# Expert weights fetched as halves of both experts of a pair, and half of the embedding's projection moved ahead of the ranks

## The chip, the core and the metric

One Trainium2 chip, and of it one core. The metric is the device time of one execution in microseconds (us). All weights and activations are float32. A matmul over 512 columns is issued as two instructions in this type, so the number of matmul instructions in the rows is twice that of the calls in the code.

## The reference

A trunk of two layers over 256 tokens of 1024 features. Each layer does, in this order:

- an attention part: RMSNorm, one input projection, eight heads of dilated attention and eight of sparse attention, and an output projection that is added to x;
- a routed feed-forward part. The normalised tokens go through a router (4 groups, 4 experts each, the best group and its two best experts). Each expert computes `silu(tok @ w_gate) * (tok @ w_up)`, weighted by the gate, times `w_down`; w_gate and w_up are 1024 x 512, w_down is 512 x 1024. The sum is added to x;
- a gated per-layer embedding: `tanh`-based gate from `rms_norm(x) @ w_ple_gate` (1024 x 1024), times `p @ w_ple_proj` (256 x 1024), added to x.

After the second layer comes a final RMSNorm. In numbers of this change: there are 16 experts a layer, each has three matrices of 2 MB, and the embedding's projection `p @ w_ple_proj` does not depend on x at all.

## The kernel before

Every engine has its own program, written out by hand; semaphores order them. SyncE issues nearly all weight DMAs in one fixed order from one queue. A layer's weights are 60 pieces of at most 2 MB (16 KB a partition): ten for attention, six for each of eight pairs of experts, two for the embedding's gate. A piece goes to one of nine slots of that size (six in `ring`, two in `work`, one in `costs`; the table `SLOT_OF`). `load_piece` (L386) waits until TensorE has finished with the piece that had the slot before (the semaphore `piece_used` counts finished pieces) and issues the DMA. `arrived(i)` in TensorE's program waits for a piece to land.

Experts are done in pairs. The 64 places of one expert fill the lower half of TensorE's columns and the 64 of the other the upper half, so that two matmuls, one for each expert, run beside each other. For pair j the order on TensorE (`pair`, L781) is: 16 calls for the gate (8 k, 2 experts; L797), 16 for up (L797), the gather of the next pair's tokens (`gather`, L752), the transposes of the activation (L772), from pair 4 on the scatter of the last pair's result (L761), and down (L836, two halves of 512 output columns, 4 f and 2 experts each). The pieces of a pair are gate of expert 0, gate of expert 1, up 0, up 1, down 0, down 1. As both experts are needed for the first k, gate, up and down each wait for two whole pieces, and both pieces are released with the last k (for down with the last f of the second half).

Ahead of the pairs stands the routing. TensorE computes the router's logits (L730, L735), VectorE finds each token's group and experts (L1405 to L1437), TensorE counts ranks with four small matmuls (L741, L742, L745), VectorE makes places and the pick matrix of pair 0 (L1453, L1463), TensorE gathers the tokens of pair 0 (L752) and starts the gate of pair 0.

After pair 7 come the last scatter, and then the embedding. Its projection is four groups (`embed(n)`, L884: two calls each; n = 2 x tile + half), each in a PSUM bank of its own. Between them x is transposed (L894) and the gate's four groups are computed (`ple_gate`, L903). The order is embed 0, transpose, embed 1, transpose, embed 2, gate 0, gate 1, embed 3, gate 2, gate 3. ScalarE makes the tanh of each gate group (L1104), VectorE multiplies it with the projection's bank (L1631) and adds it to x (L1634). The projection's weights are issued by ScalarE at the end of attention (L1033).

Of the kernel before, what the change touches and what calls it, by code (L numbers as in the profile page):

```python
# [14 lines left out]
P = 128  # L15
# [139 lines left out]
class Chain:  # L155
# [23 lines left out]
    th_ready=PAIRS, act_ready=PAIRS, act_turned=PAIRS, actT_ready=PAIRS, pick_turned=PAIRS - STORED,  # L179
    pickT_ready=PAIRS - STORED, down_half=PAIRS, y_act=PAIRS, y_dve=PAIRS, scattered=4 * (PAIRS - STORED),  # L180
    added=4 * (PAIRS - STORED), weighted=1, dest_ready=1, y_stored=16 * STORED, yg_in0=32, yg_in1=32, yg_added=4,
    nx_sq=2, nx_half=1, nx_ms=2, nx_rstd=2, nx_xn=2, nx_xn_dve=1, nx_turned=3, nx_hT_dve=3, nx_hT_act=4, ple_q=4, ple_z=2, ple_th=4,
    ple_x=4)
# [6 lines left out]
def build_trunk(nc, x_in, small_in, parts_in, table_in, fgain_in, w_in, w_out, w_ck1, w_cv1,  # L190
# [3 lines left out]
    with ctx:  # L194
# [114 lines left out]
        assert cut[0] >= over_from + 3 * D  # L309
        ple_w = take(2 * D).rearrange("p (k n) -> p k n", k=2)  # L310
        late = take(2 * SLOT).rearrange("p (s n) -> p s n", s=2)
        fetched = xn
# [18 lines left out]
        def sem(name):  # L331
# [14 lines left out]
            xg_ready th_ready act_ready act_turned actT_ready pick_turned pickT_ready y_act y_dve  # L346
            scattered added down_half weighted dest_ready y_stored yg_in0 yg_in1 yg_added
            nx_sq nx_half nx_ms nx_rstd nx_xn nx_xn_dve nx_turned nx_hT_dve nx_hT_act
            ple_q ple_z ple_th ple_x padded fin_half fin_sum fin_rstd fin_x fin_dve fin_act""".split()
        s = {n: sem("l_" + n) for n in names}  # L350
# [7 lines left out]
        def piece_src(l, i):  # L358

            cols = {P_KCV: (KC, 512), P_QB: (QB, 512), P_KVW: (KW, N_IN - KW), P_QA: (QA, 512),  # L360
                    P_KA: (KA, 512), P_VA: (VA, 512)}
            if i in cols:
                c, n = cols[i]
                return w_in[l, :, KT * c:KT * (c + n)]
            if i in (P_CK1, P_CV1):
                return (w_ck1 if i == P_CK1 else w_cv1)[l]
            if i in (P_WO0, P_WO1):
                return w_out[l, i - P_WO0]
            if i >= P_PG:
                return w_pg[l, i - P_PG]  # L370
            j, k = divmod(i - ATT_PIECES, PAIR_PIECES)
            return (w_eg, w_eu, w_ed)[k // 2][l, 2 * j + k % 2]

# [42 lines left out]

        PLE_BANKS = (5, 6, 4, 7)
        nsq = nx[:, 0:4]
# [35 lines left out]
        def pe_layer(pe, l):  # L454
# [282 lines left out]
            m.then_inc(s["routed"], 1)  # L737

            pe.wait_ge(s["rank_in"], cum(l, "rank_in", 1))
            lt = tab[:, C_LT:C_LT + P]  # L740
            mm(ps[:, 5, 0:TT * NE], lt, member[:].rearrange("p t n -> p (t n)"), start=True, stop=False)  # L741
            mm(ps[:, 5, NE:2 * NE], ones, member[:, 0, :], start=False, stop=True).then_inc(s["ranked"], 1)  # L742

# [37 lines left out]
            def pair(j):  # L781
# [6 lines left out]
                for b, k0 in ((0, E_GATE), (1, E_UP)):  # L788
                    i = ATT_PIECES + PAIR_PIECES * j + k0
                    arrived(i)  # L790
                    arrived(i + 1)
                    w2 = [slot8(i), slot8(i + 1)]
                    for k in range(KT):
                        if b == 0 and k in (0, KT // 2):
                            pe.wait_ge(s["xg_ready"], cum(l, "xg_ready", 2 * j + (2 if k else 1)))
                        for a in range(2):
                            m = mm(ps[a * CAP:(a + 1) * CAP, b, :], xg[:, k, a * CAP:(a + 1) * CAP],  # L797
                                   w2[a][:, k, :], start=(k == 0), stop=(k == KT - 1))
                            if k == KT - 1:
                                m.then_inc(piece_used, 1)  # L800

# [54 lines left out]
            with pe.If(pe.value_load(most_i[0:1, 0:1], min_val=0, max_val=SEQ) > CAP):  # L856
# [8 lines left out]
                with pe.Fori(0, NG * EPG * FT) as q:  # L865
                    pe.wait_ge(over[l]["over_ld"], 48 * q + 48)
                    for b, w in ((0, ow_gate), (1, ow_up)):
# [9 lines left out]
                pe.wait_ge(over[l]["over_x"], NG * EPG * FT + 1)  # L877

            pe.wait_ge(s["ple_in"], cum(l, "ple_in", 16))
            def embed(n):  # L880

                t, half = n // 2, n % 2
                for k in range(2):
                    m = mm(ps[:, PLE_BANKS[n], :], pT[:, k, t * P:(t + 1) * P],  # L884
                           ple_w[:, k, half * 512:(half + 1) * 512], start=(k == 0), stop=(k == 1))
                m.then_inc(s["ple_q"], 1)

# [28 lines left out]
            ple_gate(1)  # L916
            embed(3)
            ple_gate(2)
# [9 lines left out]
        def act_layer(act, l):  # L928
# [127 lines left out]
            act.wait_ge(s["eexp_in"], cum(l, "eexp_in", 1))  # L1056
            A(ex[:], ex[:], ACT.Exp).then_inc(s["eexp"], 1)

            for j in range(PAIRS):
# [9 lines left out]
                act.wait_ge(s["down_half"], cum(l, "down_half", j + 1))  # L1069
                if 1 <= j <= STORED:  # L1070
# [8 lines left out]
            with act.If(act.value_load(most_i[0:1, 0:1], min_val=0, max_val=SEQ) > CAP):  # L1079
                with act.Fori(0, NG * EPG) as e:  # L1080
                    for f in range(FT):

                        act.wait_ge(over[l]["over_x"], FT * e + f + 1)
                        for dst, w in ((ow_gate, w_eg), (ow_up, w_eu)):
                            act.dma_start(dst, w[l, e].rearrange("p (k n) -> p k n", n=DE)[:, :, f * P:(f + 1) * P]
                                          ).then_inc(over[l]["over_ld"], 16)
                        act.dma_start(ow_down, w_ed[l, e, :, f * D:(f + 1) * D]).then_inc(over[l]["over_ld"], 16)
                        act.wait_ge(over[l]["over_g"], 2 * FT * e + 2 * f + 1)
                        A(o_th, ps[:, 0, 0:SEQ], ACT.Tanh, scale=0.5).then_inc(over[l]["over_t"], 1)
# [112 lines left out]
        def dve_layer(dve, l, c):  # L1202
# [233 lines left out]
            for t in range(TT):  # L1436
# [16 lines left out]
            do(V.scalar_tensor_tensor(out=slot_of[:],  # L1453
                                      in0=ps[:, 5, 0:2 * NE].rearrange("p (t n) -> p t n", t=TT),
                                      scalar=1.0, in1=member[:], op0=ALU.add, op1=ALU.mult))
# [171 lines left out]
            for n in range(4):  # L1627
                t, half = n // 2, n % 2
                dve.wait_ge(s["ple_th"], cum(l, "ple_th", n + 1))
                dve.wait_ge(s["ple_q"], cum(l, "ple_q", n + 1))  # L1630
# [142 lines left out]
```

## Time and profile before

| what | value |
|---|---|
| median of 3 runs | 889.7 us (889.48 to 892.03) |
| time of the profiled execution | 891.8 us |
| its span, first to last instruction | 889.6 us |
| TensorE busy (matmuls) | 839.2 us, 94% |
| VectorE, ScalarE, GpSimd busy | 272.8, 147.8, 26.1 us |
| moved by DMA | 262.09 MB, mean 295 GB/s |

The profiled execution is one run; its span leaves out 2.2 us of its time that lie outside the first and last instruction. The 40 slices of the page are 22.2 us each: slices 9 to 18 hold the pairs of the first layer, 29 to 37 those of the second.

### The profile page before, as it was taken

The numbers are of one execution on the slowest core, as the hardware profiler recorded it, in microseconds if no ns is written. First come the engines' busy times: TensorE is split into PE (matmuls) and PEld (weight loads), VectorE is DVE, ScalarE is ACT, GpSimd is POOL, SyncE is SP. The second block draws the span as 40 slices with busy tenths as digits, with TensorE's granted clock in tenths as the row PEclk, the third lists the DMA queues.
The fourth block names the chain that finished last, engine by engine and source line by source line (L and its number), as shares of the span: only waits on it lengthen the run. The fifth ranks groups of instructions, "written<-read, shape, count | busy, mean of one in ns | idle before, by whom it ended". The sixth has DMA issues, their size and how long they took to land.

```text
span 889.6 us, 10206 instructions
## 1 busy us (share of the span) xinstructions
PE 839.2 (94%) x4164; PEld 465.6 (52%) x4164; DVE 272.8 (31%) x864; ACT 147.8 (17%) x400; POOL 26.1 (3%) x33
## 2 busy tenths in 40 slices
PE   5999999889999999999999999997999999999996
PEld 4887574454444434434488856645444344424342
DVE  2411482232121233232241118604211123313234
ACT  2010382200000000001211007702000000000010
POOL 2000000000000010000020000000000000100000
PEclk9999999979999999999999999997999999999998
DMA  9895205729999999999335822084699999999701
GB/s 380 347 360 200 103 1 227 271 74 424 429 430 425 428 423 427 427 428 422 111 145 203 339 95 95 13 336 172 262 423 430 427 425 430 423 427 428 328 1 47
DMA packets 21200, 262.09 MB, mean 295 GB/s; under 512 B 3005, under 2 KB 3005, under 8 KB 5536
## 3 DMA queue, kind: packets, MB, share of 16 engines
q1 hardware_dynamic: 18848, 254.72, 69.3%
q10 hardware_dynamic: 1152, 5.24, 1.5%
q0 software_dynamic: 1152, 1.46, 0.5%
q8 instruction: 34, 0.56, 0.3%
q14 instruction: 14, 0.11, 0.0%
HBM read 259.95 MB, written 4.19 MB: 297 GB/s over the span
## 4 chain that ended last, share of the span: by engine, by line
PE 77%; DMA 14%; DVE 4%; issue 3%; ACT 1%; POOL 0%; POOLq 0%; DVEq 0%; ACTq 0%
PE ps L797 19%; PE ps L503 12%; DMA ring<-w_expert_up_dram 10%; PE ps L836 9%; PE ps L699 6%; PE ps L752 6%; PE ps L510 5%; PE ps L903 5%; DMA costs<-w_expert_up_dram 4%; PE ps L761 3%; PE ps L634 2%; PE ps L643 1%; PE ps L884 1%; PE ps L525 1%; PE ps L633 1%
## 5 line engine op out<-in xcount | busy, mean ns | idle before, releaser
L797 PE MATMUL ps<-ring,work 128*64 128x512 f32 x736 | 197.8, 598 | 7.7 <-DMA ring<-w_expert_up_dram 7.7
L797 PEld LDWEIGHTS ps<-ring,work 128*64 128x64 f32 x736 | 65.0, 138 | 107.8 <-issue 107.6
L503 PE MATMUL ps<-hT,ring 128*128 128x256 f32 x464 | 102.9, 384 | 1.2 <-DVE hT L1220 1.2
L503 PEld LDWEIGHTS ps<-hT,ring 128*128 128x128 f32 x464 | 89.1, 193 | 14.5 <-issue 2.4
L836 PE MATMUL ps<-ring,work 128*64 128x512 f32 x288 | 70.9, 595 | 0.0
L752 PEld LDWEIGHTS ps<-work,hT 128*128 128x128 f32 x512 | 64.4, 206 | 12.3 <-issue 12.3
L797 PE MATMUL ps<-costs,work 128*64 128x512 f32 x160 | 70.4, 593 | 0.0
L752 PE MATMUL ps<-work,hT 128*128 128x128 f32 x512 | 68.0, 293 | 0.7 <-DVE work L1463 0.7
L797 PE MATMUL ps<-work 128*64 128x512 f32 x128 | 56.0, 592 | 1.9 <-DMA costs<-w_expert_up_dram 1.9
L699 PE MATMUL ps<-ring,hT 128*128 128x512 f32 x128 | 56.3, 596 | 1.4 <-ACT hT L1013 1.4
L836 PE MATMUL ps<-work 128*64 128x512 f32 x224 | 56.7, 595 | 0.0
L903 PE MATMUL ps<-ring,hT 128*128 128x512 f32 x128 | 55.8, 592 | 0.0
L1002 ACT ACTIVATE work<-work 128x128 f32<-128x128 f32 x96 | 42.5, 446 | 23.8 <-DVE work L1300 23.7
L510 PE MATMUL ps<-ring,hT 128*128 128x128 f32 (+2 forms) x192 | 44.2, 388 | 0.0
L836 PEld LDWEIGHTS ps<-ring,work 128*64 128x64 f32 x288 | 21.9, 137 | 41.5 <-issue 41.0
L1561 DVE TENSOR_TENSOR work<-work,ps 128x512 f32<-128x512 f32 x16 | 11.0, 691 | 101.2 <-PE ps L797 101.2
L1572 DVE COPY work<-ps 128x512 f32<-128x512 f32 x16 | 11.1, 693 | 99.3 <-PE ps L836 99.3
L903 PEld LDWEIGHTS ps<-ring,hT 128*128 128x128 f32 x128 | 24.3, 190 | 30.1 <-issue 30.1
L699 PEld LDWEIGHTS ps<-ring,hT 128*128 128x128 f32 x128 | 23.9, 190 | 29.7 <-issue 27.7
L761 PE MATMUL ps<-work 128*128 128x512 f32 x80 | 36.9, 600 | 1.4 <-ACT work L1063 1.4
L1061 ACT ACTIVATE work<-ps 128x512 f32<-128x512 f32 x16 | 9.6, 599 | 166.6 <-PE ps L797 166.6
L1063 ACT ACTIVATE work<-ps 128x512 f32<-128x512 f32 x16 | 9.6, 598 | 163.6 <-PE ps L772 163.6
(208 smaller groups left out, 804.8 us busy)
## 6 DMA issues: line engine op xcount, KB each, us to landing
ring<-w_expert_up_dram SPq DMA_DIRECT2D x24, 2048.0 KB, 24.3
ring<-w_expert_gate_dram SPq DMA_DIRECT2D x22, 2048.0 KB, 23.2
ring<-w_expert_down_dram SPq DMA_DIRECT2D x18, 2048.0 KB, 30.0
work<-w_expert_down_dram SPq DMA_DIRECT2D x14, 2048.0 KB, 24.3
ring<-w_in_dram SPq DMA_DIRECT2D x10, 2048.0 KB, 11.8
costs<-w_expert_gate_dram SPq DMA_DIRECT2D x6, 2048.0 KB, 28.9
ring<-w_out_dram SPq DMA_DIRECT2D x4, 2048.0 KB, 8.7
work<-w_expert_gate_dram SPq DMA_DIRECT2D x4, 2048.0 KB, 19.8
```

The source lines that it names most:

```text
L503: m = mm(ps[:, bank, c:c + SEQ], w[:, k, col:col + P], hT[:, k, :], start=(k == 0), stop=(k == KT - 1))
L510: m = mm(ps[:, bank, c:c + n], hT[:, k, t * P:(t + 1) * P], w[:, k, col:col + n], start=(k == 0), stop=(k == KT - 1))
L634: mm(ps[:, b, P:3 * P], q[:, P:SEQ], k[:, :], start=True, stop=True).then_inc(s["score"], 1)
L699: m = mm(ps[:, 4 + 2 * t + half, :], hT[:, k, t * P:(t + 1) * P], slot8(P_WO0 + half)[:, k, :], start=(k == 0), stop=(k == KT - 1))
L752: m = mm(ps[:, 2 + k // 4, (k % 4) * P:(k % 4 + 1) * P], rows[:, t, k * P:(k + 1) * P], pick[:, t, :], start=(t == 0), stop=(t == 1))
L761: mm(ps[:, SCATTER_BANKS[n], :], pickT[:, t, :], y[:, half * 512:(half + 1) * 512], start=True, stop=True).then_inc(s["scattered"], 1)
L797: m = mm(ps[a * CAP:(a + 1) * CAP, b, :], xg[:, k, a * CAP:(a + 1) * CAP], w2[a][:, k, :], start=(k == 0), stop=(k == KT - 1))
L836: m = mm(ps[a * CAP:(a + 1) * CAP, 5 + half, :], actT[:, f, a * CAP:(a + 1) * CAP], w2[a][:, f, half * 512:(half + 1) * 512], start=(f == ...
L903: m = mm(ps[:, n, :], hT[:, k, t * P:(t + 1) * P], w[:, k, :], start=(k == 0), stop=(k == KT - 1))
L1002: A(pr[:, j % BUF_W, c:c + n], cost[:, j % BUF_S, c:c + n], ACT.Exp, scale=-1.0, bias=low[:, j, t:t + 1], accum_out=den[:, j, t:t + 1]).th ...
L1561: V.tensor_tensor(act_in, a1, ps[:, 1, :], ALU.mult).then_inc(s["act_ready"], 1)
L1572: V.tensor_copy(y[:, 512:1024], ps[:, 6, :]).then_inc(s["y_dve"], 1)
```

## The change

Two things are changed.

The expert pieces are laid out anew in memory. A gate or up piece now holds, of both experts of the pair, the rows of k 0 to 3 (first piece) or k 4 to 7 (second piece). A down piece holds, of both experts, output columns 0 to 511 or 512 to 1023. The size of a piece, the number of pieces, their slots and the order of issue stay. TensorE waits for the first piece at k = 0 and for the second at k = 4, and releases each behind its last use; the same with the two halves of down. The semaphore `down_half` goes, as the release of the first down piece tells the same.

The embedding's groups 0 and 2 (the first half of the columns of both tiles) are computed behind the router's logits, ahead of the wait for `rank_in`. They go to banks 5 and 7; the ranks move from bank 5 to bank 4. ScalarE copies both banks to `kept`, the part of the projection's weights that is no longer needed, behind its two exponentials and ahead of pair 0. TensorE waits for the copies ahead of the down of pair 0. At the end of the layer groups 1 and 3 are left: transpose, embed 1, transpose, embed 3, gate 0, gate 1, gate 2, gate 3. VectorE reads groups 0 and 2 from `kept`.

```diff
-        PLE_BANKS = (5, 6, 4, 7)
+        PLE_BANKS = (5, 6, 7, 7)
@@ TensorE, behind the logits
+            pe.wait_ge(s["ple_in"], cum(l, "ple_in", 16))
+            embed(0)
+            embed(2)
+
             pe.wait_ge(s["rank_in"], cum(l, "rank_in", 1))
             lt = tab[:, C_LT:C_LT + P]
-            mm(ps[:, 5, 0:TT * NE], lt, member[:]...
-            mm(ps[:, 5, NE:2 * NE], ones, member[:, 0, :], ...
+            mm(ps[:, 4, 0:TT * NE], lt, member[:]...
+            mm(ps[:, 4, NE:2 * NE], ones, member[:, 0, :], ...
@@ TensorE, gate and up of a pair
-                    arrived(i)
-                    arrived(i + 1)
-                    w2 = [slot8(i), slot8(i + 1)]
                     for k in range(KT):
+                        part, kp = divmod(k, KT // 2)
+                        if kp == 0:
+                            arrived(i + part)
+                            w2 = home(l, i + part).rearrange("p (a k n) -> p a k n", a=2, n=DE)
                         if b == 0 and k in (0, KT // 2):
                             pe.wait_ge(s["xg_ready"], cum(l, "xg_ready", 2 * j + (2 if k else 1)))
                         for a in range(2):
                             m = mm(ps[a * CAP:(a + 1) * CAP, b, :], xg[:, k, a * CAP:(a + 1) * CAP],
-                                   w2[a][:, k, :], start=(k == 0), stop=(k == KT - 1))
-                            if k == KT - 1:
-                                m.then_inc(piece_used, 1)
+                                   w2[:, a, kp, :], start=(k == 0), stop=(k == KT - 1))
+                        if kp == KT // 2 - 1:
+                            m.then_inc(piece_used, 1)
@@ TensorE, down
                 else:
                     pe.wait_ge(s["route_done"], cum(l, "route_done", 1))
+                    pe.wait_ge(s["ple_kept"], cum(l, "ple_kept", 2))
-                arrived(i)
-                arrived(i + 1)
-                w2 = [slot(i, D), slot(i + 1, D)]
                 for half in range(2):
+                    arrived(i + half)
+                    w2 = home(l, i + half).rearrange("p (a f n) -> p a f n", a=2, n=512)
                     for f in range(FT):
                         for a in range(2):
                             m = mm(...,
-                                   w2[a][:, f, half * 512:(half + 1) * 512],
-                                   start=(f == 0), stop=(f == FT - 1))
-                            if f == FT - 1 and half == 1:
-                                m.then_inc(piece_used, 1)
-                    if half == 0:
-                        m.then_inc(s["down_half"], 1)
+                                   w2[:, a, f, :], start=(f == 0), stop=(f == FT - 1))
+                    m.then_inc(piece_used, 1)
@@ TensorE, the embedding
-            embed(0)
             turn_x(0)
             embed(1)
             turn_x(1)
-            embed(2)
+            embed(3)
             turned_in(2)
             arrived(P_PG)
             ple_gate(0)
             arrived(P_PG + 1)
             ple_gate(1)
-            embed(3)
             ple_gate(2)
@@ ScalarE, behind the exponentials
+            act.wait_ge(s["ple_q"], cum(l, "ple_q", 2))
+            for t in range(TT):
+                A(kept[:, t, :], ps[:, PLE_BANKS[2 * t], :], ACT.Copy).then_inc(s["ple_kept"], 1)
@@ VectorE, the embedding
                 do(V.scalar_tensor_tensor(out=pv[:, n % 2, :], in0=pth[:, n % 2, :], scalar=1.0,
-                                          in1=ps[:, PLE_BANKS[n], :], op0=ALU.add, op1=ALU.mult))
+                                          in1=ps[:, PLE_BANKS[n], :] if half else kept[:, t, :],
+                                          op0=ALU.add, op1=ALU.mult))
@@ host, layout of the weights
+    def row_halves(a):
+        a = A(a).reshape(DEPTH, PAIRS, 2, 2, KT // 2, P, DE)
+        return a.transpose(0, 1, 3, 5, 2, 4, 6).reshape(DEPTH, PAIRS, 2, P, -1)
+
+    def column_halves(a):
+        a = A(a).reshape(DEPTH, PAIRS, 2, FT, P, 2, 512)
+        return a.transpose(0, 1, 5, 4, 2, 3, 6).reshape(DEPTH, PAIRS, 2, P, -1)
```

The branch for experts with more than 64 tokens is adapted to the new layout; its instructions do not run with these inputs.

## Rows read from the trace of the kernel before

**Rows 1.** The page, 40 slices: granted clock in tenths; GB/s moved.
```profile
PEclk9999999979999999999999999997999999999998
GB/s 380 347 360 200 103 1 227 271 74 424 429 430 425 428 423 427 427 428 422 111 145 203 339 95 95 13 336 172 262 423 430 427 425 430 423 427 428 328 1 47
```

**Rows 2.** Busy time by stretch: stretch, its length, each engine, clock, DMA share, GB/s.
```profile
195.85:406.50 210.65, 205.22 (x1035) 89.24 (x1031) 52.00 (x114) 16.29 (x29) 4.68 (x4) 1.00 1.00 424
629.74:841.00 211.26, 205.71 (x1032) 89.05 (x1030) 52.01 (x114) 16.29 (x29) 4.55 (x4) 0.99 1.00 421
```

**Rows 3.** TensorE's timeline at L797: start, length, work; in brackets the idle time before.
```profile
297.71 0.65 PE L797 MATMUL ps<-ring,work 128*64 128x512 f32 x2 [1.82 <-DMA ring<-w_expert_up_dram]
327.56 0.61 PE L797 MATMUL ps<-work 128*64 128x512 f32 x1 [0.99 <-DMA costs<-w_expert_up_dram]
357.80 0.65 PE L797 MATMUL ps<-ring,work 128*64 128x512 f32 x2 [1.42 <-DMA ring<-w_expert_up_dram]
387.16 1.08 PE L797 MATMUL ps<-ring,work 128*64 128x512 f32 x4 [0.52 <-DMA ring<-w_expert_up_dram]
...
731.65 0.65 PE L797 MATMUL ps<-ring,work 128*64 128x512 f32 x2 [1.87 <-DMA ring<-w_expert_up_dram]
761.38 0.61 PE L797 MATMUL ps<-work 128*64 128x512 f32 x1 [0.88 <-DMA costs<-w_expert_up_dram]
792.33 1.12 PE L797 MATMUL ps<-ring,work 128*64 128x512 f32 x2 [2.12 <-DMA ring<-w_expert_up_dram]
```

**Rows 4.** Chain of waits, in order of time, the pairs: start, length, what.
```profile
349.52 6.89 PE ps L797 x32
356.41 30.61 DMA ring<-w_expert_up_dram
387.16 7.09 PE ps L797 x32
...
792.33 8.75 PE ps L797 x32
...
815.97 13.73 PE ps L797 x64
```

**Rows 5.** SyncE's timeline, weight DMAs issued; then the time to landing of the first.
```profile
195.85 0.33 SPq L386 DMA_DIRECT2D ring<-w_expert_up_dram  x1
...
DMA to landing us min/median/max: 8.1/8.1/8.1
```

**Rows 6.** Chain of waits, the embedding of the first layer.
```profile
410.14 1.72 PE ps L884 x4
```

**Rows 7.** TensorE's timeline, the routing of the first and of the second layer.
```profile
173.85 0.64 PE L730 MATMUL ps<-xn,small 128*32 128x256 f32 x8
176.19 0.62 PE L735 MATMUL ps<-tab,work 128*128 128x20 f32 x4 [0.56 <-DVE work L1399]
179.87 0.63 PE L741 MATMUL ps<-work,tab 128*128 128x32 f32 x2 [3.06 <-DVE work L1437]
182.13 6.68 PE L752 MATMUL ps<-work,hT 128*128 128x128 f32 x32 [0.37 <-DVE work L1463]
...
616.38 6.32 PE L752 MATMUL ps<-work,hT 128*128 128x128 f32 x32 [0.37 <-DVE work L1463]
```

**Rows 8.** Chain of waits, a gather of 32 matmuls in pair 5.
```profile
334.64 3.77 PE ps L752 x32
```

**Rows 9.** Busy time by stretch, around the low clock (columns as in rows 2).
```profile
173.00:176.80 3.80, 2.48 (x24) 1.28 (x24) 1.57 (x5) 3.06 (x6) 0.54 (x1) 1.00 0.91 293
177.91:188.15 10.24, 7.91 (x36) 7.83 (x37) 5.16 (x33) 0.38 (x2) 0.00 (x0) 0.50 0.12 50
```

**Rows 10.** VectorE's and ScalarE's timelines, routing.
```profile
181.01 0.19 DVE L1453 SCALAR_TENSOR_TENSOR work<-ps,work 128x32 f32<-128x32 f32 x1 [0.45 <-PE ps L742]
...
195.90 0.60 ACT L1061 ACTIVATE work<-ps 128x512 f32<-128x512 f32 x1 [15.36 <-PE ps L797]
```

More of the change, by code:

```diff
@@ L310, in build_trunk @@
         ple_w = take(2 * D).rearrange("p (k n) -> p k n", k=2)
+        kept = ple_w[:, :, 0:512]
         late = take(2 * SLOT).rearrange("p (s n) -> p s n", s=2)
@@ L346, in build_trunk @@
             xg_ready th_ready act_ready act_turned actT_ready pick_turned pickT_ready y_act y_dve
-            scattered added down_half weighted dest_ready y_stored yg_in0 yg_in1 yg_added
+            scattered added weighted dest_ready y_stored yg_in0 yg_in1 yg_added
             nx_sq nx_half nx_ms nx_rstd nx_xn nx_xn_dve nx_turned nx_hT_dve nx_hT_act
-            ple_q ple_z ple_th ple_x padded fin_half fin_sum fin_rstd fin_x fin_dve fin_act""".split()
+            ple_q ple_kept ple_z ple_th ple_x padded fin_half fin_sum fin_rstd fin_x fin_dve fin_act""".split()
         s = {n: sem("l_" + n) for n in names}
@@ L371, in piece_src @@
             j, k = divmod(i - ATT_PIECES, PAIR_PIECES)
-            return (w_eg, w_eu, w_ed)[k // 2][l, 2 * j + k % 2]
+            return (w_eg, w_eu, w_ed)[k // 2][l, j, k % 2]
         def home(l, i):
@@ L737, in pe_layer, with embed @@
             m.then_inc(s["routed"], 1)
+            def embed(n):
+                t, half = n // 2, n % 2
+                for k in range(2):
+                    m = mm(ps[:, PLE_BANKS[n], :], pT[:, k, t * P:(t + 1) * P],
+                           ple_w[:, k, half * 512:(half + 1) * 512], start=(k == 0), stop=(k == 1))
+                m.then_inc(s["ple_q"], 1)
+            pe.wait_ge(s["ple_in"], cum(l, "ple_in", 16))
+            embed(0)
+            embed(2)
             pe.wait_ge(s["rank_in"], cum(l, "rank_in", 1))
             lt = tab[:, C_LT:C_LT + P]
-            mm(ps[:, 5, 0:TT * NE], lt, member[:].rearrange("p t n -> p (t n)"), start=True, stop=False)
-            mm(ps[:, 5, NE:2 * NE], ones, member[:, 0, :], start=False, stop=True).then_inc(s["ranked"], 1)
+            mm(ps[:, 4, 0:TT * NE], lt, member[:].rearrange("p t n -> p (t n)"), start=True, stop=False)
+            mm(ps[:, 4, NE:2 * NE], ones, member[:, 0, :], start=False, stop=True).then_inc(s["ranked"], 1)
             for t in range(TT):
@@ L865, in pe_layer @@
                 with pe.Fori(0, NG * EPG * FT) as q:
-                    pe.wait_ge(over[l]["over_ld"], 48 * q + 48)
+                    pe.wait_ge(over[l]["over_ld"], 80 * q + 80)
                     for b, w in ((0, ow_gate), (1, ow_up)):
@@ L877, in pe_layer @@
                 pe.wait_ge(over[l]["over_x"], NG * EPG * FT + 1)
[L879 to L886, printed above, removed]
             def turn_x(half):
@@ L1068, in act_layer @@
                       ).then_inc(s["pickT_ready"], 1)
-                act.wait_ge(s["down_half"], cum(l, "down_half", j + 1))
+                used(act, l, ATT_PIECES + E_DOWN, j)
                 if 1 <= j <= STORED:
@@ L1079, in act_layer @@
             with act.If(act.value_load(most_i[0:1, 0:1], min_val=0, max_val=SEQ) > CAP):
-                with act.Fori(0, NG * EPG) as e:
-                    for f in range(FT):
-                        act.wait_ge(over[l]["over_x"], FT * e + f + 1)
+                with act.Fori(0, PAIRS) as j:
+                    for q in range(2 * FT):
+                        a, f = divmod(q, FT)
+                        act.wait_ge(over[l]["over_x"], 2 * FT * j + q + 1)
                         for dst, w in ((ow_gate, w_eg), (ow_up, w_eu)):
[L1085 to L1088, printed above, removed]
+                            for h in range(2):
+                                act.dma_start(dst[:, h * KT // 2:(h + 1) * KT // 2, :],
+                                              w[l, j, h].rearrange("p (a k n) -> p a k n", a=2, n=DE)
+                                              [:, a, :, f * P:(f + 1) * P]).then_inc(over[l]["over_ld"], 16)
+                        act.dma_start(ow_down.rearrange("p (h n) -> p h n", h=2),
+                                      w_ed[l, j].rearrange("h p (a f n) -> p h a f n", a=2, n=512)[:, :, a, f, :]
+                                      ).then_inc(over[l]["over_ld"], 16)
+                        act.wait_ge(over[l]["over_g"], 4 * FT * j + 2 * q + 1)
                         A(o_th, ps[:, 0, 0:SEQ], ACT.Tanh, scale=0.5).then_inc(over[l]["over_t"], 1)
@@ L1453, in dve_layer @@
             do(V.scalar_tensor_tensor(out=slot_of[:],
[L1454 removed]
+                                      in0=ps[:, 4, 0:2 * NE].rearrange("p (t n) -> p t n", t=TT),
                                       scalar=1.0, in1=member[:], op0=ALU.add, op1=ALU.mult))
@@ L1629, in dve_layer @@
                 dve.wait_ge(s["ple_th"], cum(l, "ple_th", n + 1))
-                dve.wait_ge(s["ple_q"], cum(l, "ple_q", n + 1))
+                if half:
+                    dve.wait_ge(s["ple_q"], cum(l, "ple_q", 3 + t))
+                else:
+                    dve.wait_ge(s["ple_kept"], cum(l, "ple_kept", t + 1))
                 do(V.scalar_tensor_tensor(out=pv[:, n % 2, :], in0=pth[:, n % 2, :], scalar=1.0,
-                                          in1=ps[:, PLE_BANKS[n], :], op0=ALU.add, op1=ALU.mult))
+                                          in1=ps[:, PLE_BANKS[n], :] if half else kept[:, t, :],
+                                          op0=ALU.add, op1=ALU.mult))
                 xs = x[:, t, half * 512:(half + 1) * 512]
@@ L1731, in columns @@
         return a.reshape(d, r // P, P, n).transpose(0, 2, 1, 3).reshape(d, P, -1)
-    def experts(a):
-        a = A(a)
-        return columns(a.reshape(DEPTH * NE, a.shape[2], a.shape[3])).reshape(DEPTH, NE, P, -1)
+    def row_halves(a):
[4 more added lines that the diff above has]
+        return a.transpose(0, 1, 5, 4, 2, 3, 6).reshape(DEPTH, PAIRS, 2, P, -1)
     def halves(a):
@@ L1760 @@
         "w_out": halves(w_out), "w_cmp_k1": columns(w_cmp_k1), "w_cmp_v1": columns(w_cmp_v1),
-        "w_expert_gate": experts(w_expert_gate), "w_expert_up": experts(w_expert_up),
-        "w_expert_down": experts(w_expert_down),
+        "w_expert_gate": row_halves(w_expert_gate), "w_expert_up": row_halves(w_expert_up),
+        "w_expert_down": column_halves(w_expert_down),
         "w_ple_gate": halves(w_ple_gate), "w_ple_proj": columns(w_ple_proj),
```

4 lines of the change are left out of this document (2 added, 2 removed).

## The prediction

> **What bounds the kernel now.** I read the page first, then the busy time by stretch, then TensorE's waits, and last the chain of waits, each for the pairs and for the routing apart.
>
> The GB/s line of the page shows two plateaus at 422 to 430 GB/s, in slices 9 to 18 and 29 to 37, the two runs of eight pairs [rows 1]. The busy time by stretch says how full they are: from 195.85 to 406.50 us the DMA share is 1.00 at 424 GB/s, and TensorE is busy for 205.22 of 210.65 us; in the second layer it is 1.00 at 421 GB/s and 205.71 of 211.26 us [rows 2]. So from about the start of pair 1 both are near their limit, and the DMA queue never runs dry. One piece of 2 MB takes 2.097 MB / 427 GB/s = 4.9 us, six of them 29.5 us for a pair. TensorE needs less than that for a pair, eats up its lead in the first pairs, and then waits: seven times, always at an up matmul and always for an up piece, 1.82 + 0.99 + 1.42 + 0.52 = 4.75 us in the first layer and 1.87 + 0.88 + 2.12 = 4.87 us in the second [rows 3]. None of these waits is longer than half of an up, which is 3.45 us (6.89 us for 32 instructions of a gate, the second half of the 64 taking as long [rows 4]). After the last of them the clock fell: the up at 792.33 took 8.75 us and the one at 387.16 took 7.09 [rows 4], so 1.66 us more.
>
> Outside the pairs TensorE sets the time, with one hole per layer: it idles 3.06 us ahead of the ranks, while VectorE finds groups and experts [rows 7]. Around it the granted clock is 0.50, that is 1.2 instead of 2.4 GHz, from 177.91 to 188.15 us [rows 9], and the gather of pair 0 takes 6.68 us, in the second layer 6.32 [rows 7]; in pair 5 the same 32 instructions take 3.77 [rows 8].
>
> **A. Waits on up pieces.** The new first piece holds k 0 to 3 of both experts, so an up starts when one piece is there and needs the other 3.45 us later. The piece on which TensorE waited 0.52 to 2.12 us is then due 3.45 us after the same moment, and in itself arrives in time. But waits removed bring TensorE forward, and the stream could again be too late. So the stream: where does it begin? SyncE issued at 195.85, when the gate of pair 0 had ended [rows 2, 5], and that DMA landed 8.1 us later [rows 5]; before it the queue was empty, since the piece needed the gate's slot. With half pieces the slot is free 3.45 us after the gate's start instead of 7.0. With part C the gate of pair 0 starts at 182.13 + 3.77 = 185.9, so the stream begins at 189.35, 6.5 us earlier (second layer: 616.38 + 3.77 + 3.45 = 623.6 against 629.74, 6.1 earlier). Later releases also come at half a stage; the DMA share of 1.00 says that none is lacking.
>
> The tightest places are the up pieces of pair 7. First layer: the second piece landed at 356.41 + 30.61 = 387.02 [rows 4], now 380.5. TensorE wants it at 387.16 - 4.75 - 2.9 + 3.5 = 383.0, so 2.5 us to spare. Second layer: six pieces behind the one at 792.2 it landed at 792.2 + 29.4 = 821.6, now 815.5. Pair 7 began at 815.97 and its up 6.87 later [rows 4]; minus 4.87 + 1.66, minus 2.55 of part C, plus 3.5 gives 817.3, so 1.8 us to spare. All seven waits go, and the clock fall behind the 2.12 us one with them: 4.75 + 4.87 + 1.66 = **11.3 us**. What is late next in the pairs is TensorE itself.
>
> **B. Embedding behind the pairs.** A group is four instructions in 1.72 us [rows 6]. Groups 0 and 2 leave the end. Group 3 fills the place of group 2 between the last transpose and gate 0, so ScalarE and VectorE have the same cover for their evacuation, and the place between gates 1 and 2 closes: 2 x 1.72 per layer, **6.9 us** in all.
>
> The adds of pair 7's scatter must end before the first transpose, which loses its cover of 1.72 us; they ran right behind the scatter's matmuls, about 1 us behind each, and the first transpose needs the first two of four. I count nothing, at most 0.5 us a layer. The extra copies on ScalarE are two of 0.60 us, and its next work, the tanh of pair 0, follows 15.36 us of idleness [rows 10]; nothing is queued behind them that could be late. The wait for them ahead of down comes over 20 us after they are issued. VectorE reads SBUF instead of a bank: nothing.
>
> **C. Embedding ahead of the ranks.** Two groups, 3.44 us, begin right behind L735, at 176.7, and need 3.44 us, so that the ranks go at about 180.15 to 180.3 instead of 179.87 [rows 7]: plus 0.3 to 0.4 if the clock holds. Queued behind them are the ranks, the counts and the gather, and VectorE's places wait for the ranks. From L741 to L1453 it is 1.14 us at the low clock [rows 7, 10], four matmuls 0.22 us apart; at the full one they take half that, minus 0.3 to 0.4. The two cancel.
>
> The larger matter is the clock. What preceded its fall was a stretch of small and narrow matmuls with gaps (from 173.00 to 176.80 busy for 2.48 of 3.80 us, and this with 128x256 and 128x20 shapes [rows 7, 9]) and 3.06 us of nothing. The new kernel puts eight matmuls of full width, back to back, in the place of the nothing. The sparse stretch shrinks from some 9 us to about 4, and the waits that stood in the pairs show that gaps of 1 to 1.9 us between dense work mostly left the clock alone (six of seven, [rows 3]); what is left between the ranks and the gather is of that size. So I take it that the clock holds. The gather then takes 3.77: 6.68 - 3.77 = 2.9 in the first layer, 6.32 - 3.77 = 2.55 in the second, **5.5 us** in all.
>
> The Trainium skill, page "TensorE: Matmul & The Clock Gate", section "Terms", prices low clock at its time multiplied by the share lost; that would be 5.1 us a layer for 10.24 us, 10.2 in all. In the trace 2.3 of the 10.24 us are idle and part of the rest is short matmuls that wait for VectorE [rows 9], so the gather's own difference is what I count; by the page's price the result would be 863.5.
>
> **Sum.** 11.3 + 6.9 + 5.5 = 23.7 (23.6 unrounded). The profiled execution took 891.8 us with a span of 889.6, so it becomes 868.2 with a span of 866.0. It lay 2.1 us above the median of 889.7; 1.66 of this is the fall at 792.33, which the sum takes out, so timed runs should come within half a microsecond of the same 868.2.
>
> **Rivals.**
>
> 1. *The clock falls anyway* during the embeds, as the thin stretch ahead of them (L730, L735) remains. For: it fell in both layers, and at 792.33 after a single gap of 2.12 us. Against: the same thin work at 0.5 us gaps did not lower it until the idle time had come. A short fall costs 1.66 us each, as at 792.33: 868.2 + 3.3 = 871.5. A fall of 10.24 us with TensorE always busy loses 5.1 us a layer: at most 878.4. Chance 0.22.
>
> 2. *The stream is not earlier against TensorE*, because the queue's restart is held by something else than the slot. Then landings gain only part C: 384.1 against 383.0 wanted, and 819.1 against 817.3; 1.1 + 1.8 us of waits stay: 871.1. For: the first piece after the restart takes 8.1 us and not 4.9 [rows 5]. Against: that delay moves with the issue. Chance 0.08.
>
> 3. *The new waits inside a group of matmuls stop the loading of weights ahead.* Two new places per pair (up at k 4, down between halves) would show one load each, at most 0.14 us in 32 places, 4.4 us: 872.6. Against: the gate has such a wait at k 4 already and takes 6.89 us, and gate and up together 13.73, so up without one takes 6.84 [rows 4]. Chance 0.05. That TensorE's queue pulls weight loads ahead of running matmuls is what the Trainium skill says on the same page ("Part 2: What happens when you issue a matmul"); by it alone a wait in mid-stream is suspect, and this trace shows 0.05 us for it at most.
>
> 4. *Slower.* The two matmuls that run beside each other now read their moving operand from one slot; before from two. If they got in each other's way, every one of the 768 pairs of instructions of a gate, up or down would be longer. It decides from 23.6 / 768 = 31 ns per pair on (now some 430); 60 ns each would give 868.2 + 46 = 914. Against: L730 puts eight matmuls in 0.64 us, of the same xn tile for the moving operand [rows 7]. Chance 0.03.
>
> 5. *The embeds don't run in the hole*, because their weights (issued by ScalarE at the end of attention) are late or because they delay the ranks by more: they then cost 3.44 a layer where they stand and B's gain is gone, with the idle time and the low clock as before: 868.2 + 6.9 + 5.5 = 880.6. Chance 0.02.
>
> **How the numbers follow.** Forecast 868.2, chance 0.60, own range 866 to 870. Rival 1 reaches from 870 to 878 (0.22), rivals 2 and 3 lie at 871 to 873 (0.13), the rest at 880 and above (0.05). A range of 865.0 to 873.5 leaves out the longer clock falls, rivals 4 and 5 and a little below. This kernel's runs can tell 0.3% (2.7 us) from no change. Faster 0.96, same 0.01, slower 0.03.
>
> **What would show it.** A: no idle time with a DMA as releaser at L797; the restart issue near 189 us; DMA share still 1.00 over the pairs. B: two groups of 1.72 us behind pair 7 instead of four. C: eight embed instructions from about 176.7, ranks near 180.2, a gather of 3.8 us, no granted clock of 0.50 between 170 and 190. The forecast is wrong if the gather of pair 0 still takes over 5 us, if TensorE waits on a DMA in pairs 4 to 7, or if an up with one slot takes over 7.1 us.

## The result and the profile after

| | before | changed |
|---|---|---|
| median of 5 runs | 889.48 us (889.22 to 892.03) | 866.07 us (864.32 to 866.49) |
| time of the profiled execution | 891.8 us | 864.3 us |
| its span | 889.6 us | 862.1 us |

The ratio is 0.9726, with a 95% interval of 0.9707 to 0.9744: faster by 2.7%, 23.4 us by the medians. The forecast was 868.2 us, with 866 to 870 as its own range.

The changed kernel's page, granted clock and GB/s in the same 40 slices:

```profile
PE 827.1 (96%) x4164; PEld 453.9 (53%) x4164; DVE 272.8 (32%) x864; ACT 149.7 (17%) x404; POOL 26.1 (3%) x33
PEclk9999999999999999999999999999999999999999
GB/s 378 379 356 194 126 2 174 276 181 425 431 427 427 427 424 427 428 426 424 213 140 193 367 101 98 2 341 196 277 424 430 427 427 428 423 427 427 422 18 49
```

The one slice below 9 tenths of the clock is gone; the two plateaus of the DMA are as high as in [rows 1].

Busy time by stretch, from the restart of the weight stream to the end of pair 7, one row per layer, and the stretch of TensorE's low clock in the first layer of before, at the same times (columns as in [rows 2]):

```profile
187.54:396.03 208.49, 207.80 (x1051) 88.88 (x1047) 51.99 (x114) 16.29 (x29) 4.68 (x4) 1.00 1.00 423
609.41:817.89 208.48, 207.79 (x1051) 88.76 (x1047) 51.99 (x114) 16.29 (x29) 4.55 (x4) 1.00 1.00 423
177.91:188.15 10.24, 9.46 (x62) 6.18 (x62) 4.95 (x27) 1.18 (x3) 0.00 (x0) 1.00 0.01 2
```

The stream still fills the DMA (1.00), but now TensorE is idle for 0.7 us of each of these stretches, where it was idle for over 5 us in each from the stream's start to the end of pair 7 [rows 2]. No idle time at the gate or up matmuls (now L811) has a DMA as releaser; the seven rows of [rows 3] have no counterpart. The clock is 1.00 where [rows 9] showed 0.50.

TensorE's timeline, routing of the first layer, and the answer to [rows 7]:

```profile
174.38 0.62 PE L736 MATMUL ps<-tab,work 128*128 128x20 f32 x4 [0.57 <-DVE work L1406]
174.85 3.68 PE L744 MATMUL ps<-work,small 128*128 128x512 f32 x8
178.37 0.30 PE L754 MATMUL ps<-work,tab 128*128 128x32 f32 x2
...
180.11 3.81 PE L765 MATMUL ps<-work,hT 128*128 128x128 f32 x32 [0.78 <-DVE work L1470]
```

L744 is the embedding: eight instructions fill the hole, the ranks (L754) follow with no idle time, and the gather takes 3.81 us instead of 6.68. Its counterpart in the second layer takes 3.81 too.

SyncE's timeline, the restart of the stream, and its time to landing:

```profile
187.54 0.33 SPq L387 DMA_DIRECT2D ring<-w_expert_up_dram  x1
190.98 3.76 SPq L387 DMA_DIRECT2D ring<-w_expert_down_dram  x2
...
DMA to landing us min/median/max: 8.1/8.1/8.1
```

The first issue stood at 195.85 [rows 5]; now it comes half a gate after the gate's start and the following ones are 3.4 us apart.

The chain of waits (start, length, what), the gate of pair 0, the pairs' end, and the embedding of the first layer:

```profile
183.92 13.88 PE ps L811 x64
...
370.03 13.73 PE ps L811 x64
...
389.01 7.02 PE ps L850 x32
396.03 3.63 PE ps L774 x8
399.66 0.88 PE ps L895 x8
400.54 1.72 PE ps L744 x4
402.26 0.87 PE ps L895 x8
403.13 1.72 PE ps L744 x4
404.85 24.03 PE ps L904 x56
```

The transposes of x (L895) follow the scatter (L774) at once, one group stands behind each, and gates 0 to 3 (L904) run through.

Cut at the same instructions, the two profiled executions differ by:

| stretch | before | changed | difference |
|---|---|---|---|
| start to the last transposes ahead of the first router | 173.26 | 171.46 | -1.80 |
| from there to the gate of pair 0, layer 1 | 15.55 | 12.46 | -3.09 |
| eight pairs, layer 1 | 217.70 | 212.11 | -5.59 |
| scatter and embedding, layer 1 | 40.61 | 37.16 | -3.45 |
| attention of layer 2 | 160.38 | 160.13 | -0.25 |
| to the gate of pair 0, layer 2 | 15.20 | 12.46 | -2.74 |
| eight pairs, layer 2 | 219.27 | 212.11 | -7.16 |
| the rest | 47.63 | 44.21 | -3.42 |
| sum | 889.6 | 862.1 | -27.5 |

The first row is code that the change does not touch; the last experiment comes back to it. Where the 0.25 us in the attention of layer 2 come from stays open.

### The profile page after: what moved, and what is told of

The parts are those of the page before. It is cut to its first block, busy times and chain, and to the rows that moved or that the text cites. A ratio compares the mean times of both kernels' runs of the same rounds, so it can differ in the third digit from the quotient of the medians.

```text
span 862.1 us, 10202 instructions
## 1 busy us (share of the span) xinstructions
PE 827.1 (96%) x4164; PEld 453.9 (53%) x4164; DVE 272.8 (32%) x864; ACT 149.7 (17%) x404; POOL 26.1 (3%) x33
## 3 DMA queue, kind: packets, MB, share of 16 engines
q10 hardware_dynamic: 1152, 5.24, 1.5%
## 4 chain that ended last, share of the span: by engine, by line
PE 92%; DVE 4%; issue 2%; ACT 1%; DMA 1%; POOL 0%; POOLq 0%; DVEq 0%; ACTq 0%
PE ps L811 26%; PE ps L850 13%; PE ps L504 12%; PE ps L765 7%; PE ps L700 6%; PE ps L511 5%; PE ps L904 5%; PE ps L774 4%; PE ps L635 2%; PE ps L744 2%; PE ps L644 2%; PE ps L526 1%; PE ps L634 1%; PE ps L669 1%; PE ps L567 1%
## 5 line engine op out<-in xcount | busy, mean ns | idle before, releaser
L811 PE MATMUL ps<-ring,work 128*64 128x512 f32 x736 | 160.7, 592 | 0.0
L811 PEld LDWEIGHTS ps<-ring,work 128*64 128x64 f32 x736 | 52.7, 137 | 104.2 <-issue 103.6
L765 PEld LDWEIGHTS ps<-work,hT 128*128 128x128 f32 x512 | 59.0, 191 | 13.1 <-issue 13.1
L765 PE MATMUL ps<-work,hT 128*128 128x128 f32 x512 | 62.6, 278 | 1.6 <-DVE work L1470 1.6
L850 PE MATMUL ps<-ring,work 128*64 128x512 f32 x288 | 64.0, 596 | 0.0
L904 PE MATMUL ps<-ring,hT 128*128 128x512 f32 x128 | 55.4, 592 | 0.0
L850 PE MATMUL ps<-work 128*64 128x512 f32 x224 | 49.8, 595 | 0.0
L1579 DVE COPY work<-ps 128x512 f32<-128x512 f32 x16 | 11.1, 693 | 99.0 <-PE ps L850 99.0
L904 PEld LDWEIGHTS ps<-ring,hT 128*128 128x128 f32 x128 | 24.2, 190 | 30.1 <-issue 30.1
L850 PEld LDWEIGHTS ps<-ring,work 128*64 128x64 f32 x288 | 19.8, 137 | 36.9 <-issue 36.4
L774 PE MATMUL ps<-work 128*128 128x512 f32 x80 | 36.9, 600 | 1.4 <-ACT work L1065 1.4
L1564 DVE SCALAR_TENSOR_TENSOR work<-work,ps 128x512 f32<-128x512 f32 x16 | 11.0, 690 | 81.1 <-ACT work L1063 81.1
L811 PE MATMUL ps<-costs,work 128*64 128x512 f32 x160 | 36.0, 592 | 0.0
```

The lines of the kernel that those rows point to most:

```text
L765: m = mm(ps[:, 2 + k // 4, (k % 4) * P:(k % 4 + 1) * P], rows[:, t, k * P:(k + 1) * P], pick[:, t, :], start=(t == 0), stop=(t == 1))
L774: mm(ps[:, SCATTER_BANKS[n], :], pickT[:, t, :], y[:, half * 512:(half + 1) * 512], start=True, stop=True).then_inc(s["scattered"], 1)
L904: m = mm(ps[:, n, :], hT[:, k, t * P:(t + 1) * P], w[:, k, :], start=(k == 0), stop=(k == KT - 1))
```

## Experiments

The first four experiments ran on one chip, where the kernel before took 889.01 us (median), the last four on another, where it took 889.32 us.

**Halves only.** The pieces as in the changed kernel, the embedding as before (four groups at the end, ranks in bank 5, no copies).

```diff
@@ TensorE, ahead of the ranks
-            embed(0)
-            embed(2)
@@ TensorE, the end
+            embed(0)
             turn_x(0)
             embed(1)
             turn_x(1)
-            embed(3)
+            embed(2)
...
             ple_gate(1)
+            embed(3)
             ple_gate(2)
```

> Only the pieces by halves; all four groups of the embedding stand at the end as before. Theory (the seven waits on up pieces go, with the 0.24 us that each up behind a wait is longer: 7.09 against 6.85): 889.5 - 9.6 - 1.7 = 878.2 us, no DMA wait left at the up matmuls, the gather of pair 0 still at 6.3 to 6.7 us. Rival (the stream of weights is the bound and only its last piece counts, one half stage of 3.45 us per layer): 882.6 us, with waits left in pairs 6 and 7.

Measured: 877.0 us (874.57 to 877.89), ratio 0.9872 (0.9852 to 0.9892), 12.0 us below before. No DMA wait is left. The chain of waits shows the gather of pair 0 in each layer:

```profile
180.18 5.50 PE ps L761 x32
...
607.37 5.24 PE ps L761 x32
```

5.50 and 5.24 us are less than the 6.68 and 6.32 of before. The busy time by stretch says why: in this execution the clock was at 0.50 for 6.83 us in each layer, not for 10.24. That is not typical of this kernel: the profiled execution is the fastest of its four runs, and its mean granted clock is the highest, 0.991 against 0.987, 0.988 and 0.988 in the others, so these spent longer at the low clock.

```profile
176.89:183.72 6.83, 5.43 (x24) 5.35 (x25) 3.67 (x25) 0.21 (x1) 0.00 (x0) 0.50 0.05 18
603.55:610.38 6.83, 4.89 (x22) 4.81 (x23) 4.14 (x28) 0.21 (x1) 0.00 (x0) 0.50 0.12 47
```

The rival, by which only the last piece counts, is out: the waits of pairs 6 and 7 are gone too, and the time lies 5.6 us below its 882.6.

**Embedding only.** The changed kernel with whole-expert pieces, awaited and released as before (the cut shows gate and up; down and the layout are put back in the same way).

```diff
-                        part, kp = divmod(k, KT // 2)
-                        if kp == 0:
-                            arrived(i + part)
+                    arrived(i)
+                    arrived(i + 1)
...
-                        if kp == KT // 2 - 1:
-                            m.then_inc(piece_used, 1)
+                            if k == KT - 1:
+                                m.then_inc(piece_used, 1)
```

> Only groups 0 and 2 of the embedding moved ahead of the ranks; the pieces are whole experts as before. Theory (parts add): 2 x 3.44 at the end and 2.9 + 2.7 of the gather, 12.5 us, so 877.0 us; the seven waits of 0.5 to 2.1 us stay, as the stream restarts with the slot of pair 0's gate and moves along. Rival (the stream does not move when pair 0 starts earlier): the gather's 5.6 us come back as waits, 882.6 us.

Measured: 877.91 us (876.21 to 878.7), ratio 0.9873 (0.9852 to 0.9893), 11.1 us below before. The time by line shows the waits, by line and tile, idle time at the end of a row:

```profile
L810 PE MATMUL ps<-ring,work 128*64 128x512 f32 x736 | 197.7, 598 | 8.0 <-DMA ring<-w_expert_up_dram 8.0
...
L810 PE MATMUL ps<-work 128*64 128x512 f32 x128 | 56.0, 592 | 1.5 <-DMA costs<-w_expert_up_dram 1.5
```

9.5 us in seven waits, as 9.6 before: with pair 0 earlier the whole stream is earlier, and TensorE meets it at the same places. The rival, 882.6 us, is out. Its profiled execution also had the clock fall behind the longest of them, as before. So each part earns its own: 12.0 + 11.1 = 23.1 us, against 23.4 us of the changed kernel and 23.0 us when it was run again.

**Dense work in the hole.** Halves only, with eight matmul instructions of the embedding's shape in the hole, results unused; all four groups still at the end.

```diff
+            pe.wait_ge(s["ple_in"], cum(l, "ple_in", 16))
+            for b in (4, 7):
+                for k in range(2):
+                    mm(ps[:, b, :], pT[:, k, 0:P], ple_w[:, k, 0:512], start=(k == 0), stop=(k == 1))
             pe.wait_ge(s["rank_in"], cum(l, "rank_in", 1))
```

> Pieces by halves as in the run of halves only, all four groups at the end, and in the hole ahead of the ranks eight matmul instructions of the same shape whose result nobody uses. Theory (dense work in the hole keeps the clock at 2.4 GHz, and that alone shortens the gather): granted clock 1.00 through the routing, gather 3.8 us, 5.6 us less than halves only, so 872.6 us. Rival (the gather gains by something else in the move): as halves only plus 2 x 0.4 for the later ranks, 879.0 us.

Measured: 871.09 us (871.02 to 872.85), ratio 0.9809 (0.9788 to 0.9829). This kernel does 6.9 us of useless matmuls more than halves only and is 5.9 us faster by the medians. Between the two profiled executions it is less, 3.6 us (spans of 872.4 and 868.8 us), as that of halves only had the least low clock of its runs. The chain of waits has the gathers, 3.1 us of the 3.6, and the busy time by stretch the clock from the ranks to the end of the gather:

```profile
179.99 3.81 PE ps L766 x32
...
605.26 3.81 PE ps L766 x32
```

```profile
178.80:183.80 5.00, 4.22 (x38) 4.03 (x39) 2.85 (x15) 0.00 (x0) 0.00 (x0) 1.00 0.00 2
604.00:609.10 5.10, 4.32 (x39) 4.13 (x40) 2.85 (x15) 0.00 (x0) 0.00 (x0) 1.00 0.00 0
```

The clock is 1.00 where halves only had 0.50. So the shorter gather is a matter of the clock and of nothing that is moved.

**One group in the hole.** Group 0 alone ahead of the ranks, groups 2 and 3 where they were before. (Group 2 here multiplies with weights that ScalarE's copy of group 0 has overwritten; instructions and shapes are the same.)

```diff
             embed(0)
-            embed(2)
...
             turn_x(1)
-            embed(3)
+            embed(2)
...
             ple_gate(1)
+            embed(3)
```

> The changed kernel with group 0 alone in the hole; group 2 is back behind the last transpose and group 3 between gates 1 and 2. The hole keeps 1.3 us of idle time. Theory (what a short hole leaves does not lower the clock): 866.1 + 2 x 1.72 - 2 x 0.45 (ranks no longer delayed) = 868.7 us, gather 3.8 us. Rival (half a hole and the thin matmuls ahead of it lower the clock all the same): gather over 6 us in both layers, 868.7 + 5.6 = 874.3 us.

Measured: 870.64 us (868.96 to 871.11), ratio 0.9799 (0.9781 to 0.9817), between the two. The chain of waits:

```profile
179.99 5.33 PE ps L764 x32
...
604.89 3.81 PE ps L764 x32
```

and the busy time by stretch:

```profile
179.77:183.18 3.41, 3.19 (x15) 3.22 (x16) 1.30 (x10) 0.00 (x0) 0.00 (x0) 0.50 0.01 2
...
604.90:608.70 3.80, 3.80 (x34) 3.68 (x36) 1.79 (x9) 0.00 (x0) 0.00 (x0) 1.00 0.00 0
```

With the same instructions and the same idle time ahead of the ranks (1.25 and 1.26 us) the clock fell in one layer and not in the other. Neither theory holds as stated. Only one execution was profiled, but the mean granted clock of the four runs points the same way: 0.995 or 0.996 in each, against 0.998 in nine of ten runs of the changed kernel and 0.997 in one. A mean lower by 0.002 over 867 us is 3.5 us at 0.50, about the 3.41 us of the profiled execution, so each run lost something of this size. The forecast without a fall plus one gather's loss (5.33 - 3.81 = 1.5 us) is 870.2 us, near the median. What decides whether the clock falls with half a hole stays open.

**Late release.** The changed kernel, gate and up pieces released with the last k.

```diff
-                        if kp == KT // 2 - 1:
-                            m.then_inc(piece_used, 1)
+                            if k == KT - 1:
+                                m.then_inc(piece_used, 1)
```

> The changed kernel, but both gate or up pieces are released only with the last k, as before the change; they are still awaited one by one. Theory (the earlier release moves the whole stream 3.45 us ahead, and the changed kernel has only 1.6 us to spare at the last up of the first layer and 0.8 us in the second): DMA waits of 0.5 to 1.7 us come back in pairs 6 and 7 of both layers, about 4.2 us with 1 us for restarts, 871.3 us. Rival (the stream runs at full rate whatever the release, so only the arrival counts): 866.1 us, no waits.

Measured: 871.01 us (870.89 to 871.79), ratio 0.9791 (0.9763 to 0.9818). TensorE's timeline (the fourth wait, 0.83 us at 808.70, is of the same kind):

```profile
354.82 3.65 PE L811 MATMUL ps<-ring,work 128*64 128x512 f32 x16 [0.90 <-DMA ring<-w_expert_up_dram]
384.17 3.65 PE L811 MATMUL ps<-ring,work 128*64 128x512 f32 x16 [0.50 <-DMA ring<-w_expert_up_dram]
779.02 3.65 PE L811 MATMUL ps<-ring,work 128*64 128x512 f32 x16 [1.24 <-DMA ring<-w_expert_up_dram]
```

x16 tells that the wait stands in mid-up, at the second piece. 3.5 us of waits in pairs 6 and 7, and 4.7 us of time. The rest is what a wait costs beyond its own length. Two rows without a wait show it, the gate of pair 7 and the first half of its up:

```profile
373.20 3.60 PE L811 MATMUL ps<-costs,work 128*64 128x512 f32 x16
376.63 7.04 PE L811 MATMUL ps<-ring,work 128*64 128x512 f32 x32
```

Sixteen instructions take 3.60 us from their first start to their last end, but the next begin 3.43 us after them: neighbours overlap by 0.17 us. Behind a wait nothing overlaps, and the sixteen take 3.65 us, 0.22 us more than 3.43.

**Both pieces awaited.** The changed kernel, each of gate, up and down waiting for both its pieces at the start.

```diff
                     i = ATT_PIECES + PAIR_PIECES * j + k0
+                    arrived(i + 1)
...
                 i = ATT_PIECES + PAIR_PIECES * j + E_DOWN
+                arrived(i + 1)
```

> The changed kernel, but gate, up and down each wait for both their pieces at the start; the release stays early. Theory (the up of pairs 6 and 7 starts before its second piece lands, by 1.0 and 0.5 us in the first layer and 1.6 and 0.7 us in the second): 3.8 us of waits and 1 us for restarts, 870.9 us, the waits of pairs 4 and 5 stay gone. Rival (arrival by halves is what removes the waits, release is beside the point): all seven waits return as before the change, 866.1 + 11.3 = 877.4 us.

Measured: 870.94 us (868.98 to 871.25), ratio 0.9782 (0.9753 to 0.9811). TensorE's timeline (a fourth wait of 0.77 us at 805.08):

```profile
351.13 7.09 PE L812 MATMUL ps<-ring,work 128*64 128x512 f32 x32 [1.14 <-DMA ring<-w_expert_up_dram]
380.50 7.09 PE L812 MATMUL ps<-ring,work 128*64 128x512 f32 x32 [0.52 <-DMA ring<-w_expert_up_dram]
775.46 7.09 PE L812 MATMUL ps<-ring,work 128*64 128x512 f32 x32 [1.52 <-DMA ring<-w_expert_up_dram]
```

Both rivals are out, and the two runs together say how the halves work. Arrival by halves gives 3.45 us of grace at each up, early release moves the stream ahead by the same. Either alone leaves four waits and costs 4.7 us against the changed kernel; with neither (embedding only, on the other chip) it is 11.6. So either alone wins back 6.9 of the 11.6 us, and the second adds 4.7. The two cover for each other in pairs 4 and 5, and only together they reach past pair 7.

**Three groups ahead.** A try for a better version: group 1 leaves the end as well.

```diff
-        PLE_BANKS = (5, 6, 7, 7)
+        PLE_BANKS = (0, 5, 7, 7)
+        kept1 = small[:, SM_POS:SM_POS + 512]
...
+            embed_1(0)
             turn_ffn(1, KT // 2, KT, 4)
...
             m.then_inc(s["counted"], 1)
+            embed_1(1)
...
             turn_x(0)
-            embed(1)
             turn_x(1)
```

`embed_1(k)` is one of group 1's two calls; its copy goes to a part of `small` that is dead by then, and SyncE waits for VectorE's second add ahead of loading `small` anew. TensorE waits for the copy of group 0 ahead of the gate of pair 0, which needs bank 0.

> The changed kernel with group 1 of the embedding moved too: its first call before the last transposes of x ahead of the router (a gap of 0.78 us), its second behind the counts, ahead of the gather (another gap of 0.78 us); each call is 0.86 us. Group 0 goes to bank 0, group 1 to bank 5, ScalarE copies three banks. Theory (gaps filled cost 0.1 us each, 1.72 us go at the end of each layer): 866.1 - 2 x 1.5 = 863.1 us. Rival (the calls delay the transposes and the gather by their whole length, or without group 1 between them the last transposes wait for the adds): 866.1 us or more.

Measured: 863.42 us (863.08 to 864.14), ratio 0.9702 (0.9679 to 0.9725), against 866.28 us of the changed kernel on the same chip: 2.9 us, 0.33% less. Its chain of waits behind pair 7 of the first layer, and TensorE's timeline ahead of the gather:

```profile
402.23 1.75 PE ps L907 x16
403.99 1.72 PE ps L718 x4
405.71 0.25 issue
405.95 4.10 PE ps L916 x9
```

```profile
177.42 3.68 PE L718 MATMUL ps<-work,small 128*128 128x512 f32 x8
180.94 0.30 PE L763 MATMUL ps<-work,tab 128*128 128x32 f32 x2
...
181.75 1.10 PE L724 MATMUL ps<-work,small 128*128 128x512 f32 x2
182.69 3.57 PE L775 MATMUL ps<-work,hT 128*128 128x128 f32 x30
```

One group between the transposes (L907) and the gates (L916) nearly covers the time in which ScalarE and VectorE empty the banks of the transposes; in the first layer 0.25 us show. The gap of 0.78 us ahead of the gather is filled. This kernel beats both, by little: its slowest run is as long as the changed kernel's fastest beside it (864.14 us).

**The changed kernel again.**

> The changed kernel again, beside the others on one chip. Both theories: 866.1 us as before, spread over 864.3 to 866.5 us; if the 2 us of spread are the clock at the start of the run, the first 48 matmuls of L504 take 10.6 us in a short run and 12.3 us in a long one.

Measured: 866.28 us (864.14 to 866.76), ratio 0.9730 (0.9705 to 0.9755). The chain of waits of this execution, span 864.1 us:

```profile
13.86 12.71 PE ps L504 x48
```

and of the first one of the same kernel, span 862.1 us:

```profile
13.96 10.60 PE ps L504 x48
```

The first projection of the first layer, 48 instructions at the very start, takes 2.1 us longer in one execution than in the other, and that is the difference of the spans. In the kernel before it took 12.27 us. Over the ten profiled executions it was 10.60 four times (changed, halves only, dense work, one group) and 12.3 to 12.9 six times, whatever the kernel. The busy time by stretch shows where the time goes, in this execution:

```profile
13.90:18.00 4.10, 4.10 (x10) 3.29 (x11) 0.00 (x0) 0.00 (x0) 0.00 (x0) 1.00 0.91 388
18.00:22.00 4.00, 4.00 (x20) 3.53 (x19) 0.00 (x0) 0.00 (x0) 0.00 (x0) 1.00 1.02 430
```

and in the first one:

```profile
13.90:18.00 4.10, 4.04 (x19) 3.61 (x20) 0.00 (x0) 0.00 (x0) 0.00 (x0) 1.00 0.98 420
18.00:22.00 4.00, 4.00 (x20) 3.53 (x19) 0.83 (x3) 0.00 (x0) 0.00 (x0) 1.00 1.01 426
```

Up to 18.00 us the long one counts 10 matmuls and the short one 19; behind it both count 20 in 4 us. Half the rate is what the lower clock would give, but the clock column reads 1.00 in all four rows, so that it was the clock is not shown.

## Why the prediction was right, and where it was off

- **What bounds the kernel**: as read. The pairs were bound by both TensorE and the stream, and the seven waits were what the stream cost.
- **A, waits on up pieces**: the mechanism was right, the term was too small. Foretold 11.3 us, measured 5.59 + 7.16 = 12.75. The term that was left out is the restart: an up behind a wait took 7.09 us, one without a wait half of the 13.73 us of gate and up, 6.87 [rows 4]. Seven times 0.22 us is 1.5, and 1.5 was missing. (The forecast's own 6.84 for an up without a wait, 13.73 - 6.89, would give 0.25 a wait and 1.75, a little too much.) The row stood among those of the forecast and was read only for the fall of the clock.
- **A, what is to spare**: foretold 2.5 us at the last up of the first layer and 1.8 in the second. Measured: the second up piece of pair 7 was issued at 344.9 and landed 33.8 us later at 378.7, wanted at 370.03 + 6.87 + 3.43 = 380.3, so 1.6; in the second layer 801.4 against 802.2, so 0.8. The stream came as foretold, TensorE 0.9 us earlier: three restarts ahead of that place are 0.6 us, and term C was 0.2 us larger than foretold. So this step missed for the same reason as the first. Another microsecond in the second layer and a wait would have been back.
- **The restart of the stream**: foretold near 189.3 us, in the trace 187.54 in an execution whose start was 1.8 us shorter, that is 189.3 on the same footing.
- **B, the end**: foretold 3.44 us a layer, measured 3.45 and 3.42. The transposes that lost their cover did not wait.
- **C, ranks and clock**: foretold 2.9 and 2.55 us, measured 3.09 and 2.74. The delay of the ranks was cancelled as said: from L736 or L735 to VectorE's first read of the ranks it is 178.99 - 174.38 = 4.61 us, and before it was 181.01 - 176.19 = 4.82 us [rows 7, 10]. That is 0.2 us better than cancelled, which is what C has over its forecast; the gathers themselves gained 2.87 and 2.51 us. The argument for the clock (gaps of 1 to 1.9 us leave it alone) was too confident: one group in the hole leaves 1.25 us and the clock fell in one of two layers. With two groups the gather took 3.81 us in both layers of all five profiled executions that have them (changed twice, embedding only, late release, both pieces awaited).
- The Trainium skill, page "TensorE: Matmul & The Clock Gate", section "Terms", prices low clock at its time multiplied by the share lost; by that an estimate for part C is 10.2 us. The trace gave 5.8, and the measurement decides. Of the 10.24 us at low clock in the first layer 4.2 lay ahead of the gather (177.91 to 182.13 us), over the hole and short matmuls between waits for VectorE, and little was lost there; the gather's 6.0 us of it gave back 2.9 [rows 7, 9].
- **Rivals**: a clock that falls anyway did not show; a stream held by something else is refuted by the first issue, which came 3.62 us after the gate's start (187.54 against 183.92), and by the late release (moved back by 3.45 us it brought the waits back); a cost of waits in mid-group does not show: gate and up of a pair take 13.73 us with the new wait in mid-up as without it [rows 4]; the two streams from one slot don't disturb each other, by the same row.
- **Timed runs**: 866.07 against 868.2. Of the 2.1 us, 1.8 are terms A and C; the rest is within what the start of a run varies by. The profiled span fell 3.9 us short of the forecast: 1.8 us are these two terms, 1.8 the short start, and 0.25 the attention of layer 2.

## To carry to other kernels

When engine and DMA stream are both near their limit, look at what a piece holds. If its part of the stage is the first or second half of the work, it arrives and is released half a stage better. Here each of the two alone won 6.9 us and both together 11.6, so they overlap, and the second was still needed for the last waits. Work that depends on nothing fits well into the idle time ahead of a burst; here it earned more than its own length, as TensorE's clock stayed up. Count for each wait removed also the restart behind it, and take it off what the next wait has to spare.

## What had not been expected of the hardware

- A wait costs TensorE 0.22 us more than its own length: an up behind one took 7.09 us against 6.87 (half of 13.73), and 16 instructions behind a wait in mid-up took 3.65 against 3.43.
- Useless dense matmuls of 3.44 us a layer made a kernel 5.9 us faster by the medians, 3.6 us between the profiled executions.
- The time of the low clock varies between executions of the same stretch: 10.24 us before, 6.83 in the profiled execution of halves only, 3.41 or none with one group in the hole.
- The same first 48 matmul instructions take 10.60 or 12.3 to 12.9 us from one execution to the next, which is about the 2 us by which runs of these kernels differ.
